# A hybrid decoder layer on eight cores: weight units stored as two blocks of 128 rows of 4 KB

## What was changed

The host stores each unit as two blocks, one of the left 4 KB of all 128 rows and one of their right 4 KB. The load of a unit reads row p of both blocks into partition p, so that each row comes in two pieces of 4 KB from places 512 KB apart. It is still one load with one semaphore. The two halves of the last unit, which were read from rows 8 KB apart, are each read from one block. What lands in the ring is the same.

```diff
                 if u in first_half:
-                    load(ring[slot][:, 0:UNIT // 2], w_stream[u, :, 0:UNIT // 2], first_half[u])
-                    load(ring[slot][:, UNIT // 2:], w_stream[u, :, UNIT // 2:], w_loaded[slot])
+                    load(ring[slot][:, 0:UNIT // 2], w_stream[u, 0], first_half[u])
+                    load(ring[slot][:, UNIT // 2:], w_stream[u, 1], w_loaded[slot])
                     continue
-                sp.dma_start(ring[slot][:], w_stream[u]).then_inc(w_loaded[slot], 16)
+                sp.dma_start(ring[slot][:].rearrange("p (h c) -> p h c", h=2), w_stream[u].rearrange("h p c -> p h c")).then_inc(w_loaded[slot], 16)
...
-    return (given("w_stream", (len(PLAN.units), P, UNIT)), given("w_gates", (P, KD * 2 * MH)), given("params", (P, N_VEC)),
+    return (given("w_stream", (len(PLAN.units), 2, P, UNIT // 2)), given("w_gates", (P, KD * 2 * MH)), given("params", (P, N_VEC)),
...
         stream[u] = rows.reshape(nk, P, cols).transpose(1, 0, 2).reshape(P, UNIT)
+    stream = np.ascontiguousarray(stream.reshape(-1, P, 2, UNIT // 2).transpose(0, 2, 1, 3))
```

## The program it belongs to

```
z = rms_norm(x) @ w_in                       # 2048 x 10248
att = diff_attention(q, k, v)                # 8 heads, two maps each
hm  = mlstm(silu(conv(mq, mk)), mv, i, f)    # 4 heads
y   = sigmoid(ga) * (att @ w_attn_br) + sigmoid(gm) * (hm @ w_mlstm_br)
x   = x + y @ w_out
x   = x + cross_attention(rms_norm(x) @ w_cq, rms_norm(mem) @ w_ckv) @ w_co
x   = x + square(relu(rms_norm(x) @ w_up)) @ w_down     # 2048 -> 8192 -> 2048
return rms_norm(x)
```

## The kernel as it stood

| | us |
|---|---|
| time, median of 3 runs | 858.2 (857.52 to 882.24) |
| the profiled execution, its own time | 858.56 |
| its span (slowest core; all cores 851.6 to 856.8) | 856.8 |
| TensorE matmul busy | 740.1 (86%) |
| TensorE weight load busy | 401.5 (47%) |
| VectorE busy | 185.4 (22%) |
| ScalarE busy | 142.3 (17%) |
| DMA: 39,928 packets, 281.91 MB | mean 329 GB/s |

### Profiler output for the unedited kernel

How to read it: one execution, slowest core, us unless ns; L and a number is a source line. 1 busy time by engine, 2 the same in 40 slices (tenths; PEclk the granted TensorE clock), 3 DMA queues, 4 the chain that set the end, 5 groups by cost and what they waited for, 6 DMA issues and landing times.

```text
span 856.8 us, 9386 instructions; the slowest of 8 cores (851.6 to 856.8 us)
## 1 busy us (share of the span) xinstructions
PE 740.1 (86%) x4086; PEld 401.5 (47%) x4086; DVE 185.4 (22%) x341; ACT 142.3 (17%) x236; POOL 10.0 (1%) x10
## 2 busy tenths in 40 slices
PE   8999999999999999879999899985666766666665
PEld 4465667767766898326455433321113311133333
DVE  4466732162244232251011210100000000000000
ACT  4544322131123222230000111000000000000000
POOL 1000000000000000030000000000000000000000
PEclk9999999999999999989999999999999999999999
DMA  8999988999999999999999999999999999999994
GB/s 263 331 335 337 339 297 274 334 333 340 334 339 344 333 337 337 334 337 345 345 331 343 336 333 344 344 341 337 339 343 342 332 344 339 343 335 345 334 341 147
DMA packets 39928, 281.91 MB, mean 329 GB/s; under 512 B 4432, under 2 KB 4944, under 8 KB 5968
## 3 DMA queue, kind: packets, MB, share of 16 engines
q1 hardware_dynamic: 39456, 278.96, 96.3%
q10 hardware_dynamic: 432, 2.36, 0.8%
HBM read 280.78 MB, written 0.52 MB: 328 GB/s over the span
## 4 chain that ended last, share of the span: by engine, by line
PE 62%; DMA 33%; DVE 2%; ACT 1%; issue 1%; SPq 0%; ACTq 0%
DMA ring<-w_stream 32%; PE acc L935 25%; PE key L1063 6%; PE key L1168 3%; PE key L1184 3%; PE fold L1118 3%; PE aux L1047 2%; PE key L1000 2%; PE key L1002 2%; PE key L1001 2%; PE fold L1047 2%; PE acc L932 2%; PE aux L1063 1%; PE aux L1099 1%; PE aux L1098 1%; PE aux L1100 1%
## 5 line engine op out<-in xcount | busy, mean ns | idle before, releaser
L935 PE MATMUL acc<-ring,hid 128*64 128x256 f32 (+1 forms) x768 | 127.0, 463 | 66.2 <-DMA ring<-w_stream 64.0
L935 PE MATMUL acc<-ring,normT 128*64 128x512 f32 (+1 forms) x576 | 123.8, 574 | 29.9 <-DMA ring<-w_stream 29.9
L935 PEld LDWEIGHTS acc<-ring,hid 128*64 128x64 f32 x768 | 52.1, 138 | 136.1 <-DMA ring<-w_stream 98.3
L935 PEld LDWEIGHTS acc<-ring,normT 128*64 128x64 f32 x576 | 38.8, 136 | 109.5 <-issue 61.6
L935 PE MATMUL acc<-ring,h_own 128*64 128x512 f32 x384 | 88.0, 598 | 0.0
L935 PEld LDWEIGHTS acc<-ring,h_own 128*64 128x64 f32 x384 | 25.5, 136 | 46.1 <-issue 44.8
L1353 ACT ACTIVATE part<-acc 128x512 f32<-128x512 f32 (+1 forms) x17 | 9.9, 583 | 222.2 <-PE acc L935 222.2
L1927 DVE TENSOR_TENSOR y_rows<-acc,x_rows 128x256 f32<-128x256 f32 (+1 forms) x3 | 1.5, 512 | 190.9 <-PE acc L935 190.9
L1680 DVE TENSOR_TENSOR relu<-relu,rs_own 128x512 f32<-128x512 f32 x8 | 5.5, 692 | 141.0 <-ACT relu L1370 141.0
L1063 PE MATMUL key<-xg_hi,q_hi 128*128 128x512 f32 (+2 forms) x96 | 33.8, 352 | 0.0
L1337 ACT ACTIVATE sq<-y_rows 128x256 f32<-128x256 f32 (+1 forms) x3 | 1.5, 488 | 180.4 <-DVE y_rows L1927 180.4
(11 more groups left out here) (278 smaller groups left out, 875.9 us busy)
## 6 DMA issues: line engine op xcount, KB each, us to landing
ring<-w_stream SPq DMA_DIRECT2D x255, 1024.0 KB, 22.2
x_raw<-x_all SPq DMA_DIRECT2D x4, 1024.0 KB, 14.3
x_nat<-x_rows SPq DMA_DIRECT2D x4, 1024.0 KB, 9.5
memg<-mem_all ACTq DMA_DIRECT2D x2, 1024.0 KB, 14.7
ring<-w_stream SPq DMA_DIRECT2D x2, 512.0 KB, 29.8
x_ext<-x_own SPq DMA_DIRECT2D x1, 608.0 KB, 18.9
choice<-tables SPq DMA_DIRECT2D x1, 274.0 KB, 28.0
distance<-tables SPq DMA_DIRECT2D x1, 256.0 KB, 30.3
```

The lines of the kernel that those rows point to most:

```text
L935: ins = nc.tensor.matmul(bank[acc][e * TOK:(e + 1) * TOK, 0:half], src[:, k, :], w[:, e * half:(e + 1) * half], start=k == 0, stop=k == nk ...
```

## Forecast, written ahead of the run

The prediction took the DMA transfers of the weight stream to set the time from 504 to 804 us, with TensorE full too earlier. 32,640 added packets at 0 ns summed to 0 us: 859 us, range 848 to 888.

## Timing with the edit

Run time went up by 1.4%.

The change took 871.0 us (median of 8 executions, 869.89 to 872.5) against 859.4 us before (median of 8, 857.52 to 902.12); the ratio is 1.0142, 95% interval 1.0128 to 1.0156. The other six have a median of 858.5 us, so the change costs 12 us, which is less than 2% and well clear of noise. The time lies inside the predicted range, but not at its centre, which was "no change".

What follows compares the result with a forecast made beforehand.

Steps and rivals of the forecast that it cites:

- The transfers set the time in the second half, and a slower transfer would cost nearly from end to end: From 504 to 804 us, full DMA engines at 339 to 341 GB/s bound the kernel; earlier, DMA share is near 1.00.
- 32,640 added packets, 2,040 for each engine: In the weight stream, 255 loads each get 128 more packets; the bytes stay and nothing is removed.
- the 33 ns of slack: Room claimed in loaded engines: 8 KB takes 385 ns, 4 KB about 160 ns at the stream's end, so overhead is hidden.
- The sum: For the whole weight stream, 32,640 added packets x 0 ns = 0 us, leaving the time at 859 us.
- The strongest way to slower: Unhidden fixed packet cost, from 20 to 50 us: 17 ns each, 35 us, 893 us; slower by over 2% had 0.25.
- The range of 848 to 888 us, and 0.68 for a change within 2%: Whole kernel: 859 us predicted; chances 0.07 faster by over 2%, 0.68 within 2%, 0.25 slower by over 2%.

## Afterwards

### Why the prediction missed the loss, though its range held

The change took the kernel from 858.5 to 871.0 us, and the main cause of this 1.4% is the count of packets. Each added packet of the weight stream costs 7 to 9 ns beside the time of its bytes: 8 KB, which took 384.2 ns as one packet, took 392.6 ns as two where the DMA engines are full (400 to 800 us, mean of all cores). With 4 KB pieces stored side by side, so without the change's jumps, the kernel was slower by 1.6% (1.4 to 1.8); with 8 KB packets and the same gaps in memory it was 0.3% faster than the kernel before (0.1 to 0.5), and with 8 KB packets and jumps of 512 KB 0.4% faster (0.1 to 0.6). With packets of 2 KB it was 5.2% slower, in the single execution that can be compared. That the layouts with 8 KB packets came out slightly faster is not explained.

- **"The transfers set the time in the second half, and a slower transfer would cost nearly from end to end": right for the first part, nearly so for the second.** The DMA engines stayed full while their rate fell from 339 to 341 down to 332 to 334 GB/s. Up to some 550 us TensorE was only 2.1 us late; the loss became visible where the units stored ahead had run out, at 557 us in place of 569 us, though part of it had been gathered before.
- **"32,640 added packets, 2,040 for each engine": right.** The page shows 72,568 against 39,928.
- **"A packet's own overhead fits into the 33 ns of slack, since what the engines share limits them": this step failed.** It set the mean time of a loaded engine, 385 ns for 8 KB and so 193 ns for 4 KB, against the 160 ns of a 4 KB packet that nothing else delays (an unhindered one), and took the difference as room in every packet. The packet records show that there is no such room. Two thirds of the 8 KB packets lie within 5 ns of 309 ns, about the shortest that any takes (307 ns); the mean is 386 ns because of the others. An unhindered packet has no delay in which a fixed cost could hide, and in the held-up ones it wasn't hidden either: what delays add went by the bytes, 77 ns for 8 KB before and 2 x 38 ns after. The right comparison was at equal conditions: 2 x 159 - 309 = 9 ns. All of it stood in the trace of the kernel before, where the 256 packets of 4 KB have a median of 159 ns, the 8 KB ones of 309 ns, and the packets of 4 bytes, 16 for each load, one of 9 ns.
- **The sum was then mis-sized as 0 us.** 2,040 x 9 ns is 18 us of engine time. Measured by the shares of the three main queues, engine time went from 97.3% of 856.8 us to 97.9% of 868.2 us, 834 to 850 us on the two slowest cores, so 16 us or 8 ns a packet; on the mean of all eight cores it is 14 us or 7 ns. The span grew by 11.4 us, because the engines had stood idle for 23 us and after the change for 18. About half of that is seen from 120 to 150 us, where TensorE frees the ring's slots too slowly; the windows of before and of after, with DMA share and GB/s last:

```profile
120.00:150.00 30.00, 30.00 (x176) 19.31 (x175) 8.68 (x22) 6.97 (x11) 0.00 (x0) 1.00 0.79 262
```

```profile
120.00:150.00 30.00, 30.00 (x172) 18.88 (x171) 8.68 (x22) 6.97 (x11) 0.00 (x0) 1.00 0.87 277
```

  The share rose by 0.08 of 30 us, 2.4 us, while TensorE stayed full; on the mean of all eight cores it went from 0.81 to 0.88. That this part was free is read from the traces; no run isolated it.
- **The strongest way to slower, a fixed cost that isn't hidden, 17 ns a packet and 893 us: the right mechanism at twice its size.** It was worked out from 20 to 50 us, where 639 packets of 1 to 5 KB ran among 1,034 of 8 KB, and was given less weight because that stretch might have had a slower shared memory. The packet records say no: the 8 KB packets there took 379.5 ns on average, less than the 385 ns assumed. What made the excess too large is that the smaller packets, 2.3 KB on average, were held up by 38 ns each, about twice as much for each byte as the 8 KB ones (70 ns); why is open.
- **The range of 848 to 888 us, and 0.68 for a change within 2%: both came true, but not for the reason given.** The centre rested on a cost of nothing. The 16 us of engine time that the packets did cost are 1.9% of the span, and a cost not much larger would have made the kernel slower by over 2%, so that it stayed within 2% is partly luck.

On the cost of a packet the Trainium skill, in "DMA: Bandwidth & Descriptors", section "Why small descriptors are slow (HBM only)", says that each packet has a fixed overhead of about 3 cycles on the engine's inner bus, at 32 bytes a cycle, beside 32 bytes of descriptor data. An estimate from that page of the Trainium skill: 2 x (128 + 3) cycles against 256 + 3 is 1.2% more for 8 KB as two packets. The trace agrees in direction and has more, 318 against 309 ns, 2.9% for an unhindered pair. The same page of the Trainium skill, under "Where 436 GB/s comes from", holds that loads from the chip's memory are bound by the memory's share of about 358 GB/s for each core. By that alone packets of 4 KB would cost nothing; here the full engines ran at 339 to 341 GB/s and then at 332 to 334, and the measurement decides.

### What to carry to other kernels

A stream that keeps its engines full need not hide small fixed costs. Look at the distribution of packet times, not only at their mean: here the median was the unhindered time, and the added packets were paid for nearly in full, with 7 to 9 ns each on their engine, which is 1.4% of the kernel for rows of 4 KB in place of 8 KB. In such a stream make the contiguous piece as long as the partition's row allows; and when the layout in memory is changed for another reason, measure the distance between rows too.

### What the runs showed of the hardware that was not expected

- Unhindered packets take 84 ns for 2 KB, 159 ns for 4 KB and 309 ns for 8 KB, on every core: 9 ns, and 75 ns for each 2 KB, which is 27 GB/s for one engine. A packet of 4 bytes takes the 9 ns alone.
- Where the rows of one load lie can cost far more than the packets. With all 128 rows of a load 2,097,152 bytes apart (256 units of 8 KB, a power of two) the stream ran at 129 GB/s, where the kernel before had 329 on its chip, and the kernel took 2,187 us, 2.5 times as long. Jumps of 524,288 bytes between alternate rows cost nothing (0.9963, 0.9939 to 0.9988).
- In the run with rows 2.1 MB apart TensorE was busy for only 52% of the span, and its mean granted clock was 0.68; before the change it was busy for 86% and had 0.99.
